# Forgetting-attention entry after the first expert layer: norm scale and shift applied as columns at PSUM eviction, first value block computed per token tile

### What is the reference?

```python
def modulate(x, shift, scale):
    return x * (1 + scale[:, None, :]) + shift[:, None, :]
...
def shared_kv(x_a, cond, kv_ada_w, kv_ada_b, kv_w, kv_fb):
    shift, scale = jnp.split(cond @ kv_ada_w + kv_ada_b, 2, axis=-1)
    u = modulate(x_a, shift, scale)
    proj = u @ kv_w
    k = proj[..., :D_MODEL].reshape(bsz, L, ATTN_HEADS, ATTN_HEAD_DIM)
    v = proj[..., D_MODEL:2 * D_MODEL].reshape(bsz, L, ATTN_HEADS, ATTN_HEAD_DIM)
    log_f = jax.nn.log_sigmoid((proj[..., 2 * D_MODEL:] + kv_fb).astype(F32))
    cum_f = jnp.cumsum(log_f, axis=1)
...
    for layer in range(DEPTH):
        mod = cond @ ada_w[layer] + ada_b[layer]
        shift1, scale1, gate1, shift2, scale2, gate2 = jnp.split(mod, 6, axis=-1)
        h = modulate(x, shift1, scale1)
...
            y = forgetting_attention(h, attn_w_q[b], attn_w_o[b], k_sh, v_sh, cf_sh)
        x = layer_norm(DN_ALPHA * x + (1 + gate1[:, None, :]) * y, ln1_g[layer], ln1_b[layer])
        h = modulate(x, shift2, scale2)
        y = moe_ffn(h, moe_w_router[layer], moe_bias[layer], moe_w1[layer], moe_w3[layer],
                    moe_w2[layer], moe_ws1[layer], moe_ws3[layer], moe_ws2[layer])
        x = layer_norm(DN_ALPHA * x + (1 + gate2[:, None, :]) * y, ln2_g[layer], ln2_b[layer])
        if layer == N_A_LAYERS - 1:
            k_sh, v_sh, cf_sh = shared_kv(x, cond, kv_ada_w, kv_ada_b, kv_w, kv_fb)
```

### What does the change do?

1. For layer 0, X is left as the normed rows without scale and shift. A new small tensor `ucol` holds, per feature, norm scale x modulation scale and norm shift x modulation scale + modulation shift, for keys and values and for queries, and the evictions of uT and qhT apply those. POOL scales and shifts X itself later, after the qhT transposes, for the residual.
2. Both halves of uT are evicted by ACT, one tile behind the norm, within the loop of the norm.
3. The first value block (`vw`, 0) is computed per token tile as HT's tiles arrive, ahead of the keys; its weights come first in the ring.
4. Expert 62 (next to last) goes into the odd sum instead of the even one and the last three scatters of that sum follow one another; the even sum is loaded after expert 60, and the first key block's weights after expert 61. The sums' part of this holds for both layers.
5. `logf` and `cumf` lie in `dtx`; the DVE order puts the forget gates ahead of the key evictions.

```diff
@@ -183,6 +184,8 @@
         ga = sb("ga", [P, T, F])
         lncol = sb("lncol", [P, 2, 4, KC])
         nbias = sb("nbias", [P, T])
+        ln2col = sb("ln2col", [P, 2, KC])
+        ucol = sb("ucol", [P, 4, KC])
         dtx = sb("dtx", [P, T, HEADS])
         dts = sb("dts", [P, T, HEADS])
...
+                      for i in range(2))
         ssum = sb("ssum", [P, T])
...
@@ -408,15 +413,19 @@
         ADA_OF = (len(ada_blocks) - ADA_PAIRED // 2, ADA_PAIRED // 2)
 
         V_FROM, V_COLS = (0, 336, 680), (336, 344, 344)
+        def vw_item(n):
+            return ("vw", n), cols_of(kv_w, D + V_FROM[n], V_COLS[n])
+        items.append(vw_item(0))
         for n in range(2):
             items.append((("kvw", n), cols_of(kv_w, 512 * n)))
-        for n in range(3):
-            items.append((("vw", n), cols_of(kv_w, D + V_FROM[n], V_COLS[n])))
+        for n in range(1, 3):
+            items.append(vw_item(n))
         for n in range(2):
             items.append((("wq", n), cols_of(attn_w_q[0], 512 * n)))
         for n in range(2):
             items.append((("wo", n), cols_of(attn_w_o[0], 512 * n)))
         n_items1 = len(items)
+        KEYS_0 = n_items0 + 1
         LOADS = {("vw", 0): 2, ("w_out", 1, 1): 0}
...
@@ -856,11 +868,24 @@
 
 
             def attention():
-                def ready(t):
-                    pe.wait_ge(x_ready, T + t + 1)
-                turn("uT", X, ready)
+                w, tag = take(("vw", 0))
+
+                def values_0(t):
+                    turned("uT", t)
+                    b = 2 + t % 2
+                    ps = claim(b)
+                    for k in range(KC):
+                        mm = pe.matmul(ps[:, 0:AH + V_COLS[0]], HT[:, k, tok(t)], w[:, k, 0:AH + V_COLS[0]],
+                                       start=(k == 0), stop=(k == KC - 1))
+                    fill(mm, b, ("v", 0, t))
+
                 for t in range(T):
-                    turned("uT", t)
+                    pe.wait_ge(tail_ready, t + 1)
+                    turn_one("uT", X, t)
+                    if t:
+                        values_0(t - 1)
+                values_0(T - 1)
+                done_item(tag, ("v", 0, T - 1))
                 nb = 0
                 for n in range(2):
                     w, tag = take(("kvw", n))
@@ -874,10 +899,9 @@
                         fill(mm, b, ("kT", 4 * n + j))
                     done_item(tag, ("kT", 4 * n + 3))
 
-                for n in range(3):
+                for n in range(1, 3):
                     w, tag = take(("vw", n))
-                    own = AH if n == 0 else 0
-                    width = own + V_COLS[n]
+                    width = V_COLS[n]
                     for t in range(T):
                         b = (0, 1, 2, 3)[nb % 4]
...
 
+            def move_normed(name, t, half, n):
+                ps = until_filled(act, (name, t, half))
+                for j in range(4):
+                    k = 4 * half + j
+                    ins = act.activation(HT[:, k, TILES[t]], ps[:, P * j:P * j + P], ACT.Identity,
+                                         scale=ucol[:, n, k:k + 1], bias=ucol[:, n + 1, k:k + 1])
+                ins.then_inc(drained[MARK[(name, t, half)][0]], 1)
+
+            def move_u(t):
+                act.wait_ge(ucol_ready, 2)
+                for half in range(2):
+                    move_normed("uT", t, half, 0)
+
             def until_mod(l, v):
                 until_drained(act, ("mod", l, (8 * v) // 4))
                 until_drained(act, ("mod", l, (8 * v) // 4 + 1))
@@ -1252,25 +1289,25 @@
                     act.wait_ge(tail_bias_ready, T * l + t + 1)
                     act.activation(X[:, t, :], SH[:, t, :], ACT.Identity,
                                    scale=rstd[:, t:t + 1], bias=nbias[:, t:t + 1]).then_inc(tail_ready, 1)
+                    if l == 0 and t:
+                        move_u(t - 1)
+                if l == 0:
+                    move_u(T - 1)
 
             def attention():
-                for v in (0, 1):
-                    until_mod("kv", v)
-                move_modulated("uT", 0, HT, MODC[("kv", 1)], MODC[("kv", 0)])
+                softplus_act(dts[:, 0:2, :].rearrange("p a b -> p (a b)"), T * AH, lambda: act.wait_ge(soft_dve, 9))
+                softplus_ln(T * AH, 10)
                 for j in range(0, KC, 2):
                     ps = until_filled(act, ("kT", j))
                     act.activation(kT[0][0:HD, j, :], ps[0:HD, :], ACT.Copy)
                     act.activation(kT[1][HD:P, j, :], ps[HD:P, :], ACT.Copy).then_inc(drained[MARK[("kT", j)][0]], 1)
-                softplus_act(dts[:, 0:2, :].rearrange("p a b -> p (a b)"), T * AH, lambda: act.wait_ge(soft_dve, 9))
-                softplus_ln(T * AH, 10)
                 for n in range(1, 3):
                     for t in range(0, T, 2):
                         ps = until_filled(act, ("v", n, t))
                         act.activation(vtok[:, t, V_FROM[n]:V_FROM[n] + V_COLS[n]], ps[:, 0:V_COLS[n]], ACT.Copy
                                        ).then_inc(drained[MARK[("v", n, t)][0]], 1)
-                for v in (SHIFT1, SCALE1):
-                    until_mod(1, v)
-                move_modulated("qhT", 0, HT, MODC[(1, SCALE1)], MODC[(1, SHIFT1)])
+                for t in range(T):
+                    move_normed("qhT", t, 0, 2)
                 for j in range(0, KC, 2):
                     ps = until_filled(act, ("qT", j))
                     act.activation(qT[0][0:HD, j, :], ps[0:HD, :], ACT.Copy, scale=-ASCALE)
...
@@ -1540,6 +1577,13 @@
                 dve.tensor_tensor(lncol[:, :, LNG, :], lncol[:, :, LNG, :], lncol[:, :, S2, :], ALU.mult
                                   ).then_inc(lncol_ready, 1)
                 dve.wait_ge(lncol_ready, 2)
+                for n, scale, shift in ((0, MODC[("kv", 1)], MODC[("kv", 0)]),
+                                        (2, MODC[(1, SCALE1)], MODC[(1, SHIFT1)])):
+                    dve.tensor_tensor(ucol[:, n, :], ln2col[:, 0, :], mod[:, scale:scale + KC], ALU.mult)
+                    step(dve.tensor_tensor(ucol[:, n + 1, :], ln2col[:, 1, :], mod[:, scale:scale + KC], ALU.mult))
+                    settle()
+                    dve.tensor_tensor(ucol[:, n + 1, :], ucol[:, n + 1, :], mod[:, shift:shift + KC], ALU.add
+                                      ).then_inc(ucol_ready, 1)
 
             def move_h(l, t, half):
 
...
@@ -1808,27 +1854,23 @@
                     dve.wait_ge(tail_ready, T * l + t + 1)
                     if t == 0:
                         dve.wait_ge(lnrow_in, 32 * (k + 1))
-                    dve.tensor_tensor(X[:, t, :], X[:, t, :], lnrow_moe[0], ALU.mult).then_inc(ln_scaled, 1)
+                    step(dve.tensor_tensor(X[:, t, :], X[:, t, :], lnrow_moe[0], ALU.mult))
+                    settle()
+                    dve.tensor_tensor(X[:, t, :], X[:, t, :], lnrow_moe[1], ALU.add).then_inc(x_ready, 1)
                 for t in range(T):
                     step(add_sums(SUMS - 1, t))
                     statistics(k, t, SH)
-                    if t:
+                    if l and t:
                         scale(t - 1)
                     dve.wait_ge(sd_ready, 2 + T * k + t)
                     step(dve.reciprocal(rstd[:, t:t + 1], sd[:, t:t + 1]))
                     settle()
                     dve.tensor_scalar(nbias[:, t:t + 1], mv[:, t, 0:1], rstd[:, t:t + 1], -1.0, ALU.mult, ALU.mult
                                       ).then_inc(tail_bias_ready, 1)
-                scale(T - 1)
+                if l:
+                    scale(T - 1)
 
             def attention():
-                for v in (0, 1):
-                    until_mod("kv", v)
-                move_modulated("uT", 1, HT, MODC[("kv", 1)], MODC[("kv", 0)])
-                for j in range(1, KC, 2):
-                    ps = until_filled(dve, ("kT", j))
-                    dve.tensor_copy(kT[0][0:HD, j, :], ps[0:HD, :])
-                    dve.tensor_copy(kT[1][HD:P, j, :], ps[HD:P, :]).then_inc(drained[MARK[("kT", j)][0]], 1)
                 x2 = dts[:, 0:2, :].rearrange("p a b -> p (a b)")
                 for t in range(T):
                     ps = until_filled(dve, ("v", 0, t))
@@ -1839,6 +1881,10 @@
                 soft(dve.tensor_scalar(x2, x2, 1.0, None, ALU.mult))
                 softplus(x2, logf[:, :, :].rearrange("p a b -> p (a b)"), T * AH, 4)
                 dve.tensor_scalar(logf[:, :, :], logf[:, :, :], -1.0, None, ALU.mult).then_inc(logf_ready, 1)
+                for j in range(1, KC, 2):
+                    ps = until_filled(dve, ("kT", j))
+                    dve.tensor_copy(kT[0][0:HD, j, :], ps[0:HD, :])
+                    dve.tensor_copy(kT[1][HD:P, j, :], ps[HD:P, :]).then_inc(drained[MARK[("kT", j)][0]], 1)
                 for n in range(1, 3):
                     for t in range(1, T, 2):
                         ps = until_filled(dve, ("v", n, t))
@@ -1849,7 +1895,12 @@
```

(96 more changed lines are left out.)

### What did one profiled run look like?

The page is one execution under the profiler, slowest core; times in us unless marked ns, Lnnn a source line. Parts: engine busy times, 40 slices in busy tenths (PEclk is TensorE's granted clock), DMA queues, the critical chain, the costliest instruction groups (busy, mean ns, idle before and its releaser), DMA issues.

```text
span 1968.0 us, 29217 instructions
## 1 busy us (share of the span) xinstructions
PE 1778.7 (90%) x9688; PEld 1245.1 (63%) x9688; DVE 910.6 (46%) x2017; ACT 729.1 (37%) x1873; POOL 731.7 (37%) x814
## 2 busy tenths in 40 slices
PE   2899999988999799999999299999997999999990
PEld 1644444476644488888888146548754888888880
DVE  4567763377523454444333701127544543443336
ACT  2433320065312444444444201114344444444441
POOL 4133310046221486555554350000034865555542
PEclk9799999999999899999999599999998999999995
DMA  9475646561200889999995702210118999999955
GB/s 341 149 257 212 243 171 207 180 216 44 70 22 11 311 288 348 338 327 321 333 326 150 237 29 80 79 54 1 38 55 309 284 337 325 319 334 346 339 148 165
DMA packets 168206, 410.33 MB, mean 209 GB/s; under 512 B 35908, under 2 KB 43444, under 8 KB 168116
## 3 DMA queue, kind: packets, MB, share of 16 engines
q1 hardware_dynamic: 130100, 337.76, 47.3%
q0 software_dynamic: 38016, 71.42, 14.7%
HBM read 394.22 MB, written 81.85 MB: 242 GB/s over the span
## 4 chain that ended last, share of the span: by engine, by line
PE 82%; DVE 7%; DMA 3%; POOL 3%; issue 2%; ACT 2%; SPq 0%; POOLq 0%; DVEq 0%; ACTq 0%
PE psum L782 24%; PE psum L794 11%; PE psum L760 6%; PE psum L689 6%; PE psum L558 6%; PE psum L544 5%; PE psum L872 3%; PE psum L913 3%; PE psum L886 3%; DVE arena L1345 3%; PE psum L983 2%; PE psum L930 2%; PE psum L952 2%; PE psum L659 2%; PE psum L484 1%
## 5 line engine op out<-in xcount | busy, mean ns | idle before, releaser
L1212 ACT ACTIVATE arena<-psum,lncol 128x128 f32<-128x128 f32 x1024 | 370.8, 467 | 416.0 <-PE psum L760 415.9
L782 PE MATMUL psum<-arena 128*128 128x128 f32 x4096 | 501.1, 278 | 0.0
L782 PEld LDWEIGHTS psum<-arena 128*128 128x128 f32 x4096 | 478.4, 193 | 1.0 <-issue 1.0
L794 PE MATMUL psum<-arena 128*128 128x512 f32 x512 | 241.1, 593 | 0.4 <-DVE arena L1734 0.4
L1716 DVE COPY arena<-arena 128x1 f32 (+1 forms) x128 | 19.7, 154 | 463.4 <-PE psum L782 463.4
L2071 POOL DMA_INDIRECT expert_sum<-arena,idx x128 | 205.4, 1605 | 38.7 <-issue 37.1
L1734 DVE SCALAR_TENSOR_TENSOR arena<-psum,arena 128x512 f32<-128x512 f32 x256 | 182.1, 744 | 14.6 <-PE psum L794 14.3
L544 PE MATMUL psum<-arena 128*128 128x512 f32 x384 | 180.6, 633 | 0.0
L2042 POOL TENSOR_TENSOR passed<-ones 128x1 f32<-128x1 f32 x256 | 52.3, 204 | 312.8 <-DVE arena L1734 301.3
L760 PEld LDWEIGHTS psum<-ident,arena 128*128 128x128 f32 x1024 | 122.0, 143 | 73.3 <-issue 64.3
L2002 POOL DMA_DIRECT2D h_rows<-arena x8 | 4.9, 611 | 421.8 <-ACT arena L1042 421.8
(11 more groups left out here) (257 smaller groups left out, 2267.8 us busy)
## 6 DMA issues: line engine op xcount, KB each, us to landing
arena<-in_moe_w_dram SPq DMA_DIRECT2D x384, 512.0 KB, 6.1
arena<-in_ada_w_dram SPq DMA_DIRECT2D x32, 1024.0 KB, 5.3
arena<-in_ssm_w_in_dram SPq DMA_DIRECT2D x10, 2048.0 KB, 10.3
arena<-in_ada_w_dram SPq DMA_DIRECT2D x8, 2048.0 KB, 11.2
arena<-in_ssm_w_out_dram SPq DMA_DIRECT2D x4, 2048.0 KB, 9.6
expert_sum<-arena SPq DMA_DIRECT2D x4, 2048.0 KB, 15.4
arena<-expert_sum SPq DMA_DIRECT2D x16, 512.0 KB, 7.9
arena<-in_kv_ada_w_dram SPq DMA_DIRECT2D x4, 1024.0 KB, 5.4
```

What stands on the lines that cost most here:

```text
L782: mm = pe.matmul(psum[:, b, 0:P], w[:, k, :], xeT[u % 2][:, k, :], start=(k == 0), stop=(k == KC - 1))
L794: mm = pe.matmul(psum[:, b, :], aT[u % 2], exp_w[u][:, 2, 512 * n:512 * n + 512], start=True, stop=True)
L1212: ins = act.activation(xeT[u % 2][:, k, :], psum[:, b, P * j:P * j + P], ACT.Identity, scale=h_scale(l, k), bias=h_shift(l, k))
```

### How fast was the old version?

| what | value |
|---|---|
| times of 3 runs | 1958.24, 1961.81, 1969.46 us; median 1961.81 us |
| profiled execution, its time and its span | 1969.73 us, span 1968.0 us |
| mean granted TensorE clock | 0.954 |
| busy: PE, DVE, ACT, POOL | 1778.7, 910.6, 729.1, 731.7 us |
| chain that ended last | PE 82%, DVE 7%, DMA 3%, POOL 3%, issue 2%, ACT 2% |

### What did the forecast say?

TensorE's wait after layer 0's experts was taken as bound by returning expert sums, then the tile-by-tile norm. Gains of 19.1 + 2.7 - 6, about 16 us, plus 1 to 1.5 us in layer 1 gave 1944.5 us, range 1937 to 1954.

### What happened to the run time?

New time over old: 0.9954, so close to no change.

The changed kernel takes 1953.88 us in the median of 7 runs (1950.13 to 1957.25), the kernel before 1964.25 us (1958.24 to 1969.46, 7 runs). The ratio is 0.9954, 95% interval 0.9941 to 0.9968: some 9 us less. The profiled executions differ by more (spans 1968.0 and 1953.2 us), because the one profiled before was among its slowest; so the profiles serve for stretches and the ratios for totals.

What follows compares the result with a forecast made beforehand.

Steps and rivals of the forecast that it cites:

- the odd sum comes only 1 us earlier: After layer 0's last expert: first odd-sum tile only 1 us earlier, since the last scatters now follow one another.
- Gain at the end of layer 1: End of layer 1: the earlier loads of the sums give another 1 to 1.5 us.
- the value block: TensorE's wait after layer 0's experts: the first value block, 19.1 us of work at full clock, goes into it.
- the low clock: TensorE's restart after layer 0's experts: about 2.7 us, paid during the values and no longer by the keys.
- the pace and the start: Layer 0's norm: ACT sets some 5.4 us a tile; value weights land near 1112 us, keys start near 1138 us.
- one way to end slower: Layer 0: value weights in 64-byte pieces come far later, TensorE stands until about 1150 us; near 1965 us; slower 0.02.

### Why was the prediction right in direction and half right in size?

The prediction forecast 1944.5 us, some 17 us less than before; the measured gain is 9 us (ratio 0.9954). **The main cause of the measured outcome is large effects of opposite sign**: the first value block computed in a stretch where TensorE had stood idle gives some 13 us, the rest of the change (the fold of scale and shift out of the norm, with the evictions and POOL's passes that it moves) some 9 us, and the new order of the last experts' scatters and loads takes some 12.5 us back. Shown by undoing parts: with the scatters and loads as before the changed kernel reached 0.9890 of the kernel before, with the value block computed only when all four tiles are there 1.0018, with both undone 0.9956.

**The step that failed: the odd sum comes only 1 us earlier.** The prediction saw that the last scatters now follow one another and counted the earlier loads as a gain, but put at nothing what these loads do to the scatters beside them. It forecast the first tile of the odd sum 1 us sooner. Counted from the last expert's TensorE work, DVE's first add of that sum came at 20.3 us instead of 15.2, so 5.1 us later. The scatters of experts 61, 62 and 63 took 8.8, 7.3 and 5.1 us to land, since 2 MB of sum loads ran beside the first and 2 MB of key weights beside the second, and now all three lie in one chain. With expert 62 back in the even sum and the loads in their old places, the one scatter on the chain took 4.2 us and the odd sum's loads were issued 7.3 us after the last expert instead of 17.0. Everything behind it moved along: TensorE waited 29.2 us for the first value weights, queued behind the odd sum, and 23.1 us with the old order.

The slowing goes with the loads and not with the order: leaving the three scatters in a row but loading the sum later moved the slow one to the third place (5.2, 3.7 and 9.4 us, the loads issued just around the last), and loading only the key weights later brought the second from 7.3 to 4.5 us. The Trainium skill's page DMA: Bandwidth & Descriptors, section Queues, rings and completion order, says that each DMA engine takes turns between the queues that have work, a packet at a time. By that rule a scatter beside 2 MB of loads gets only a part of the engines. These times agree with it in direction; no run here isolates the turns.

**Gain at the end of layer 1: failed for the same reason.** The prediction gave 1 to 1.5 us for the earlier loads; the stretch from the last expert to the end grew from 45.5 to 46.9 us. The three scatters took 9.0, 5.1 and 4.5 us there, the first of them beside the sum's loads. With the old order of scatters the stretch was 42.6 us. The 2.9 us under the kernel before are read from the traces as the norm's, and no run undoes them alone: DVE now does the shift as well as the scale, 1.22 us more a tile, but its adds take 1.28 us where two took 3.27 us while POOL worked on the tile before (the kernel before, in layer 1), and the last tile's shift takes 1.22 us on DVE where it took 2.34 us on POOL.

```profile
1945.87 2.33 POOL L1992 TENSOR_TENSOR arena<-arena 128x1024 f32<-128x1024 f32 x1 [20.28 <-DVE arena L1811]
...
1946.01 3.27 DVE L1796 SCALAR_TENSOR_TENSOR arena<-arena,gsum 128x1024 f32<-128x1024 f32 x1
```

The prediction used that pair of numbers for layer 0 and did not look at what the same edit does in layer 1. The page SBUF — State Buffer, section SBUF: two separate sides, of the Trainium skill states that a DVE operation with two SBUF inputs and a GpSimd operation that reads SBUF lock each other out for a whole instruction. The trace agrees: 3.27 us before, 1.28 us in every add of the norm once POOL was gone from it.

**What was right: the value block.** The prediction put 19.1 us of TensorE work into the wait, with the low clock paid on the values instead of the keys. With the block computed only when all four tiles are there, the keys started 67.7 us after the last expert instead of 56.3, that is 11.4 us later. The low clock is indeed paid on the block, which took 21.5 us in the changed kernel where it had taken 19.1, and the keys ran in 54.93 us where the kernel before needed 57.92. Another 1.7 us, which the prediction did not have, came at the queries, below.

**What was right within a few us: the pace and the start.** The prediction expected the first value weights 26 us after the last expert and the keys 52 us after it; with the scatters' part undone these were 23.1 and 50.0 us, in the changed kernel 29.2 and 56.3. From the weights to the keys it said 26 us, and both kernels took 27. The kernel before started its keys 45.8 us after the last expert. So the block and the clock give 19.1 + 3.0 us, the queries 1.7 us, and the later start of the keys takes 10.5 us back in the changed kernel and 4.2 us with the scatters' part undone. That makes 13.3 and 19.6 us; the stretch from the last expert to the scores shrank by 13.2 and 19.4 us, where 16 us were forecast.

Without the scatters' part the forecast was too small, 17 us where the kernel without it gained 22, and with it too large. The gains that it had not counted, 1.7 us at the queries and most of the 2.9 us at the end, hid a part of the loss, and that was luck. Its one way to end slower, first value weights held up by their 64-byte pieces, did not occur: these pieces landed in 6.7 us, ahead of the block's main load.

What stays open: by the profiles the scatters' part costs 6.2 us in layer 0 and 4.3 us in layer 1 with the value block computed tile by tile, 6.8 and 1.6 us with it computed as a whole; the ratios give 12.6 and 12.2 us in all, each good to some 4 us, and the profiles do not say where the rest would lie. How much of it is order alone and how much the slowing was not separated fully: in no run did all three scatters in a row go without a load beside one of them. An estimate says that order alone costs next to nothing: in the kernel with the three in a row and the sum loaded later, DVE's first add of the odd sum came 17.8 us after the last expert, and with the 9.4 us scatter at the 5.1 to 5.3 us that it took elsewhere it would come at some 13.6 us, against 14.6 us with two sums.

### What carries over to other kernels?

When a change reorders transfers around a wait, price each transfer by the load that will run beside it, not by its time alone; an early bulk load is not free if a short transfer that the chain waits for shares its time. In this kernel, scatters spread over two targets could hide one behind the other, and giving that up for an earlier load of one target lost more than it gave. When a change has several parts and the total is small, undo them one by one: here a gain of 9 us was one of 22 us with a loss of 12.5 us inside it.

### What was not expected of the hardware?

The last three scatters with addition of layer 0 moved 0.32, 0.12 and 0.32 MB in the trace, not the 512 KB of 128 rows, as the kernel has rows out of range dropped. Over all kernels each took 3.7 to 5.5 us from issue to landing with no bulk load issued just ahead of it or beside its start, and 7.3 to 9.4 us with 2 MB of loads issued around it (8.8 and 7.3 us in the changed kernel, 9.1 us without the early key load, 9.4 us without early loads). The same scatter, that of expert 62, took 3.7 to 4.5 us without such loads and 7.3 us beside them.

The queries' block ran at a full granted clock in the changed kernel and at 0.97 in the kernel before, on the same 128 instructions behind the same short wait (busy time by stretch, the kernel after and then the kernel before):

```profile
1242.00:1298.00 56.00, 55.17 (x128) 24.24 (x128) 4.56 (x8) 6.02 (x9) 17.17 (x8) 1.00 0.14 48
```

```profile
1256.00:1312.00 56.00, 56.00 (x127) 24.58 (x127) 4.13 (x6) 6.01 (x9) 0.00 (x0) 0.97 0.14 48
```

The block took 56.88 us before and 55.19 us after. All four kernels that compute the first value block tile by tile took 55.2 us for it, and the three that compute it as a whole 56.9 us at 0.97. Why the low clock is missing in the one case is open.
